# c and u projections with stationary weights, query weights ahead of the output weights, and the second token set's steps inside the first routing

## The chip, the cores and the metric

The kernel runs on the eight cores of one Trainium2 chip. Every core runs the same program on its own 64 of the 512 tokens. The metric is the device time of the slowest core, in microseconds (us). The cores exchange nothing.

## What is computed

A decoder block over 512 tokens of 1024 features, all in float32:

```python
xn = rms_norm(h, norm1_g)
cb, cc, cu, q, k, v, g_conv, g_attn = split(xn @ w_in)             # eight projections, 1024 wide each
y_conv = (cb * causal_dwconv3(cc * cu)) @ w_out_conv               # kernel of 3 taps over tokens
y_attn = diff_attention(rope(q), rope(k), v) @ w_out_attn
h = h + (sigmoid(g_conv) * y_conv + sigmoid(g_attn) * y_attn) @ w_o
xn = rms_norm(h, norm2_g)
query = xn @ w_q                                                   # 8 heads x 2 x 128
s1, s2 = query[..., 0, :] @ keys1.T, query[..., 1, :] @ keys2.T    # 128 keys each
experts = the 16 best of (16 best of s1) + (16 best of s2), of 16384, per head
h = h + sum over 8 heads x 16: gelu(xn . u[expert]) * softmax gate * v[expert]
out = rms_norm(h, final_norm_g)
```

The convolution of c times u over three tokens needs, besides a core's own 64 tokens, the two before them (the halo): 66 tokens.

## The kernel before

**Weights.** Each 1024 x 1024 matrix arrives in four chunks of 1.05 MB (`LOADS`, lines 73 to 75). SP issues them strictly in that order (`load`, line 431, and the loop at line 447). Most go through a ring of seven buffers (`RINGED`, `RING`): a chunk may be issued when the chunk seven places earlier has been used (`released`, line 395). The four ao chunks have buffers of their own (`late`) and are issued when the score maxima are done. The four wo chunks too (`wo`), issued when all eight products of rows under probabilities are done (`px_mm`, line 438). p0 and p1, the two halves of the product-key query weights, come last, in the ring. The eighth of them, p1's last, takes the buffer of p0's first.

**TensorE's order** is written out by hand (lines 1227 to 1473): key tiles (three float32r matmuls per step, lines 1149 to 1151), c and u in four parts, keys(5) after the second part and keys(6) after the last, turns of c*u, b, keys(7), q, gates, scores, transposed probabilities, rows under the probabilities (`rows_under`) with values between, then the tail. A c or u part (`project_part`, line 1121) has the 64 tokens stationary (128x64) and 512 weight columns moving; the two halves of the features go to partitions 0 to 63 and 64 to 127 of a bank, side by side. `project_halo` (line 1137) does the two halo tokens of both c and u with 2 stationary columns, four at a time side by side, into bank 0. The product c*u then has tokens on partitions and must be turned for the convolution: four transposes of `cu` (line 1245) and four matmuls of the halo rows against `ext` (line 1250), which ScalarE copies to `cuT` (line 619). The small product for lambda (line 1256, 2 moving columns) follows.

**The tail.** The 64 tokens are split in two sets of 32, and a feature row is spread over four partition quarters (`by_quarter`, line 1341). For a set: `attn_out` (ao), `mix_set` on VectorE, `turn_mixed`, `out_projection` (wo), `hidden_set` on VectorE (sum, turned hidden rows, inverse root, gained rows), `turn_hidden`, `sum_squares`, `unit_queries` (p0 or p1), `unit_keys`, and on VectorE `route`. There are four units, numbered by query half and set; `route(0)` finds the experts of unit 0: the first of them at line 1027, the next seven in `decode(0, 1, 8)`, then the other eight. `route(0)` stands ahead of `mix_set(1)` and `hidden_set(1)`. TensorE spreads the last gain rows ahead of attn_out (line 1428) into bank 7, and makes token rows (`token_rows`) after each unit_keys.

**Experts.** POOL gathers one expert of 128 partitions (u and v rows, 1.05 MB) at a time (`gather`, loop at line 518), 64 slots in all, into 19 buffers (`GSLOTS`): eight uv buffers, then the four wo buffers once wo is used, then seven ring buffers once p0 or p1 is used, then round again as the weighted sums release them. VectorE forms the dot products (`dot`, line 1062), ScalarE the gelu, VectorE the weights, TensorE the weighted sums (line 1469, recorded at line 1344).

```python
def released(name, part):
    if name == "k":
        return (kw_lo_done, 2 * part) if part else (k0_lo_done, K_PARTS)
    return w_used, USES.index((name, part)) + 1
...
elif name == "wo":
    if part == 0:
        sp.wait_ge(px_mm, DC)
elif RINGED.index((name, part)) >= RING:
    sp.wait_ge(*released(*RINGED[RINGED.index((name, part)) - RING]))
```

Of the kernel before, what the change touches and what calls it, by code (L numbers as in the profile page):

```python
# [23 lines left out]
ALU = mybir.AluOpType  # L24
# [56 lines left out]
DIAG_SET, IDENT_MADE, FOLD_MADE, FOLD4_MADE, PAIR_MADE, ONES_SET, RAMP_SET, EXT_MADE = range(1, 9)  # L81
KEY_BANKS = (7, 1, 3, 0)
RINGED = [load for load in LOADS if load[0] not in APART]
# [5 lines left out]
HALO_BANK = 0  # L89
# [6 lines left out]
UV_SLOTS = 8  # L96
GSLOTS = UV_SLOTS + CHUNKS + RING
# [5 lines left out]
CONST = {"sign": 1, "own_end": 1, "seen_end": 1, "ext_on": 1, "iota": TOPK, "cos": HD // 2, "sin": HD // 2}  # L103
MADE = {"ident": P, "fold": OWN, "fold4": TQ, "pair": P, "ext": P, "ones": P}
# [34 lines left out]
def decoder_block(nc, x_tok, x_first, x_rest, k_first, weights, consts, params, last_gain, rope_k, experts, out):  # L139
    ctx = ExitStack()  # L140
    with ctx:
# [3 lines left out]
        def space(stack):  # L145
# [60 lines left out]
        c_sb = a1("c_sb", [P, HALF])  # L206
        cu = a1("cu", [P, HALF])
        u_halo = a1("u_halo", [P, HALF])
        cu_halo = a1("cu_halo", [P, HALF])
# [3 lines left out]
        z_a = c_sb[:].rearrange("p (h j t) -> p h j t", h=2, j=J)  # L213
# [65 lines left out]
        uv = sb("uv", [P, UV_SLOTS - FIRST_SLOTS, 2 * D])  # L279
# [32 lines left out]
        halo_zero, c_out, halo_out, cu_ready, halo_ready = (  # L312
            sem("halo_zero"), sem("c_out"), sem("halo_out"), sem("cu_ready"), sem("halo_ready"))
        cuT_mm, cuT_out, b_out, bT_mm, bz_ready = (
            sem("cuT_mm"), sem("cuT_out"), sem("b_out"), sem("bT_mm"), sem("bz_ready"))
        o_sq, o_std, o_ready, oT_mm, attn_ready = sem("o_squares"), sem("o_std"), sem("o_ready"), sem("oT_mm"), sem("attn_ready")
        gates_out, mix_ready, mT_mm, mixT_ready = sem("gates_out"), sem("mix_ready"), sem("mT_mm"), sem("mixT_ready")
        wo_in = [sem(f"wo_landed{k}") for k in range(CHUNKS)]
# [24 lines left out]
        ext = made_sb[:, columns(MADE, "ext")]  # L343
# [3 lines left out]
        ext_on = const_sb[:, columns(CONST, "ext_on")]  # L347
# [14 lines left out]
        def chunk_in(name, part):  # L362

            if name == "wo":
                return wo[:, part]
            return late[:, part] if name == LATE else ring[:, RINGED.index((name, part)) % RING]

        P_SLOTS = [RINGED.index((name, part)) % RING for name, part in chunks("p0") + chunks("p1")]
        P_USE = [1, 1, 1, 3, 3, 3, 3]

        def uv_slot(s):

            n = s % GSLOTS
            if n < FIRST_SLOTS:
                return uv_first[:, n]
            if n < UV_SLOTS:
                return uv[:, n - FIRST_SLOTS]
            return wo[:, n - UV_SLOTS] if n < UV_SLOTS + CHUNKS else ring[:, P_SLOTS[n - UV_SLOTS - CHUNKS + 1]]

# [3 lines left out]
        def chunk_sem(name, part):  # L383
            if name == "wo":
                return wo_in[part]
            return late_in[part] if name == LATE else w_in[RINGED.index((name, part)) % RING]

        def landed(name, part):

            if name in APART:  # L390
                return chunk_sem(name, part), 16
# [38 lines left out]
        def _(sp):  # L430
            def load(name, part):
# [15 lines left out]
            for name, part in LOADS[1:]:  # L447
# [21 lines left out]
        def _(pool):  # L469
# [41 lines left out]
            pool.tensor_scalar(made["ext"], made["ident"], ext_on, None, ALU.mult).then_inc(tables_made, 1)  # L511
# [6 lines left out]
            for s in range(SLOTS - LAST):  # L518
# [7 lines left out]
                elif UV_SLOTS + CHUNKS <= s < GSLOTS:  # L526

                    pool.wait_ge(w_used, sec_done("p0" if P_USE[s - UV_SLOTS - CHUNKS] == 1 else "p1"))
# [15 lines left out]
        def _(act):  # L544
# [137 lines left out]
            def spread_rows():  # L682

                act.wait_ge(last_mm, 1)
                copy(rows_sb[:].rearrange("p r n -> p (r n)"), bank[:, 7]).then_inc(last_out, 1)
# [53 lines left out]
            spread_rows()  # L739
# [30 lines left out]
        def _(dve):  # L770
# [56 lines left out]
            def convolve():  # L827
# [5 lines left out]
                dve.wait_ge(cuT_out, 2)  # L833
# [67 lines left out]
            v.memset(cu_halo[:], 0.0).then_inc(halo_zero, 1)  # L901
# [65 lines left out]
            def hidden_set(k):  # L967
# [5 lines left out]
                for cols in PIECES:  # L973
                    v.tensor_tensor(h_sb[:, k, cols], bank[:, WO_BANK, cols], h_sb[:, k, cols], ALU.add).then_inc(h_ready, 1)
                for j in range(2):
# [594 lines left out]
```

## Time and profile before

| what | us |
|---|---|
| median of 3 runs (lowest, highest) | 409.04 (408.38, 409.93) |
| the profiled execution, its own time | 410.86 |
| its span on the slowest core, core 3 | 408.0 |
| spans of the other cores | 403.7 to 407.3 |
| TensorE busy | 261.8 (64%) |
| VectorE busy | 197.4 (48%) |
| ScalarE busy | 99.0 (24%) |
| DMA moved | 126.73 MB, mean 311 GB/s |

Of the DMA bytes, 67.11 MB are expert rows (queue q0) and 58.14 MB are weights and inputs (q1). Busy time of TensorE is modelled and its matmuls overlap, so its share is no measure of how full it is. A window row gives, for a stretch, each engine's busy time with its count of instructions, the clock granted to TensorE (1.00 is 2.4 GHz, 0.50 is 1.2 GHz), the share of the 16 DMA engines and what they moved. An f32 matmul call of the kernel appears as two load and two matmul records, a float32r one as one of each.

### The profile page before, as it was taken

Reading aid. Unit: us, or ns where it says so; the run is one execution under the profiler, and the core shown is the slowest. Engines: PE = TensorE matmul, PEld = TensorE weight load, DVE = VectorE, ACT = ScalarE, POOL = GpSimd, SP = SyncE. Lnnn points to the kernel's source line nnn. Section 1 sums busy time; section 2 is a strip of 40 time slices with the busy share of each in tenths; the row PEclk is TensorE's granted clock in tenths of the full one; section 3 lists DMA queues with packets and bytes.
Section 4 is the critical chain, followed back from the end, with each engine's and each line's share of the span. In section 5 each row is a group of like instructions: output and inputs, shape, how many; then the busy total and the mean of one; then the engine's idle time right before and its main releaser. Section 6 shows DMA issues by size and latency. Waiting matters only on the chain.

```text
span 408.0 us, 4847 instructions; the slowest of 8 cores (403.7 to 408.0 us)
## 1 busy us (share of the span) xinstructions
PE 261.8 (64%) x1880; PEld 132.7 (33%) x1880; DVE 197.4 (48%) x501; ACT 99.0 (24%) x189; POOL 91.0 (22%) x99
## 2 busy tenths in 40 slices
PE   7899999999989999656486825160623333123443
PEld 3686345453337774322242412020211111001111
DVE  2729962523750005014526049999973444444453
ACT  3776941421455123001011030112000000000003
POOL 3138000000000000001650035463684432230000
PEclk9999999999989999888596585556686565656555
DMA  7999999999999919994899999999999999999992
GB/s 221 305 313 344 342 334 326 330 341 333 340 338 341 341 35 284 317 345 174 265 320 343 343 340 334 344 333 341 330 331 330 339 328 343 345 336 333 341 319 84
DMA packets 19662, 126.73 MB, mean 311 GB/s; under 512 B 2452, under 2 KB 2836, under 8 KB 5304
## 3 DMA queue, kind: packets, MB, share of 16 engines
q0 software_dynamic: 9504, 67.11, 48.8%
q1 hardware_dynamic: 9272, 58.14, 42.8%
q10 hardware_dynamic: 864, 1.18, 0.9%
q8 instruction: 14, 0.23, 0.2%
q14 instruction: 8, 0.07, 0.1%
HBM read 126.17 MB, written 0.26 MB: 310 GB/s over the span
## 4 chain that ended last, share of the span: by engine, by line
PE 36%; DMA 33%; DVE 18%; issue 6%; ACT 4%; POOL 1%; SPq 1%; POOLq 0%; DVEq 0%; ACTq 0%
DMA ring<-in_weights 13%; DMA uv<-in_experts,last_rows 10%; DMA uv<-in_experts,expert 10%; PE bank L1128 10%; DVE junk_d L1070 8%; PE bank L1344 7%; PE bank L1149 5%; PE bank L1150 4%; PE bank L1151 4%; PE bank L1319 2%; PE bank L1144 2%; POOL uv L471 1%; DVE ms L861 1%; ACT sga L661 1%; PE bank L1156 1%
## 5 line engine op out<-in xcount | busy, mean ns | idle before, releaser
L1344 PE MATMUL bank<-ring,spread 128*32 128x256 f32 x168 | 19.3, 621 | 42.2 <-DVE spread L1081 42.2
L471 POOL DMA_INDIRECT uv_first<-in_experts,expert x8 | 9.4, 1170 | 163.8 <-DVE expert L1027 151.9
L1128 PE MATMUL bank<-ring,xT_own 128*64 128x512 f32 x192 | 43.4, 597 | 0.0
L730 ACT ACTIVATE hid<-dots,rs 128x4 f32<-128x4 f32 (+2 forms) x20 | 6.0, 299 | 134.7 <-DVE dots L1070 134.7
L1344 PE MATMUL bank<-uv,spread 128*32 128x256 f32 x184 | 20.8, 600 | 26.0 <-DVE spread L1081 25.0
L1070 DVE CUSTOM_DVE_ANT_0 junk_d<-ring,xd 128x1024 bf16<-128x1024 f32 x21 | 25.7, 1225 | 23.7 <-DMA ring<-in_experts,expert 23.0
L1070 DVE CUSTOM_DVE_ANT_0 junk_d<-uv,xd 128x1024 bf16<-128x1024 f32 x23 | 28.2, 1227 | 16.9 <-DMA uv<-in_experts,expert 14.6
L471 POOL DMA_INDIRECT ring<-in_experts,expert x21 | 22.9, 1090 | 48.9 <-PE bank L1344 44.9
L1344 PE MATMUL bank<-ring,hgT 128*32 128x256 f32 x256 | 22.3, 514 | 8.1 <-DMA ring<-in_weights 8.0
L1344 PE MATMUL bank<-wo,spread 128*32 128x256 f32 x96 | 10.9, 613 | 24.8 <-DVE spread L1081 24.8
L471 POOL DMA_INDIRECT uv<-in_experts,expert x21 | 23.3, 1107 | 13.3 <-PE bank L1344 8.7
L1344 PEld LDWEIGHTS bank<-ring,spread 128*32 128x32 f32 x168 | 7.1, 166 | 54.0 <-DVE spread L1081 47.0
L546 ACT ACTIVATE k_rot<-bank 32x512 f32<-32x512 f32 x32 | 18.9, 590 | 12.0 <-PE bank L1151 8.3
L1128 PEld LDWEIGHTS bank<-ring,xT_own 128*64 128x64 f32 x192 | 12.9, 136 | 25.6 <-issue 25.6
L1344 PEld LDWEIGHTS bank<-uv,spread 128*32 128x32 f32 x184 | 7.2, 154 | 38.6 <-DVE spread L1081 30.9
L781 DVE TENSOR_SCALAR ms_eps<-stat 128x4 f32<-128x4 f32 x2 | 0.3, 170 | 38.5 <-ACT junk_a L677 34.0
L1070 DVE CUSTOM_DVE_ANT_0 junk_d<-wo,xd 128x1024 bf16<-128x1024 f32 x12 | 14.7, 1226 | 7.6 <-DMA wo<-in_experts,expert 6.8
L1344 PE MATMUL bank<-uv_first,spread 128*32 128x256 f32 x64 | 7.2, 560 | 15.3 <-DVE spread L1081 15.3
L471 POOL DMA_INDIRECT wo<-in_experts,expert x12 | 13.5, 1124 | 14.9 <-PE bank L1344 12.6
L1344 PEld LDWEIGHTS bank<-ring,hgT 128*32 128x32 f32 x256 | 9.7, 144 | 19.1 <-DMA ring<-in_weights 9.4
L1344 PEld LDWEIGHTS bank<-wo,spread 128*32 128x32 f32 x96 | 4.0, 163 | 30.8 <-DVE spread L1081 27.0
L1070 DVE CUSTOM_DVE_ANT_0 junk_d<-uv_first,xd 128x1024 bf16<-128x1024 f32 x8 | 9.8, 1226 | 8.0 <-DMA uv_first<-in_experts,expert 7.5
(236 smaller groups left out, 512.9 us busy)
## 6 DMA issues: line engine op xcount, KB each, us to landing
ring<-in_weights SPq DMA_DIRECT2D x42, 1024.0 KB, 15.2
late<-in_weights SPq DMA_DIRECT2D x4, 1024.0 KB, 20.7
wo<-in_weights SPq DMA_DIRECT2D x4, 1024.0 KB, 11.2
x_sb<-in_x_tok SPq DMA_DIRECT2D x4, 512.0 KB, 17.5
xT_raw<-in_x_rest SPq DMA_DIRECT2D x3, 512.0 KB, 9.7
ring<-in_k_first ACTq DMA_DIRECT2D x4, 256.0 KB, 9.4
ring<-in_weights SPq DMA_DIRECT2D x2, 512.0 KB, 15.4
xT_raw<-in_x_first SPq DMA_DIRECT2D x2, 256.0 KB, 4.1
```

Of the source, the lines that this page charges most:

```text
L471: pool.indirect_dma_start(out=dst, out_offset=None, in_=table, in_offset=bass.IndirectOffsetOnAxis(ap=rows, axis=0)).then_inc(landed, 16)
L546: return act.activation(dst, src, ACT.Copy, **kw)
L661: act.activation(sga[at_quarter(g), k], bank[at:at + TQ, 2, g % 2 * QW:(g % 2 + 1) * QW], ACT.Sigmoid)\
L730: act.activation(hid[:, slots[0]:slots[-1] + 1], dots[:, slots[0]:slots[-1] + 1], ACT.Gelu, scale=rs_2[:, set_of(slots[0]):set_of(slots[0] ...
L1070: v.tensor_tensor_reduce(junk_d[:], uv_slot(s)[:, 0:D], xd[:, set_of(s)], 1.0, 0.0, ALU.mult, ALU.add, accum_out=dots[:, s:s + 1]).then_in ...
L1128: last = pe.matmul(bank[half * OWN:(half + 1) * OWN, b], lhs(2 * part + c), w[:, c, half], start=fresh and part == 0 and c == 0, stop=part ...
L1144: last = pe.matmul(bank[at:at + HALO, HALO_BANK], xT_own[:, 2 * part + c, OWN:EXT], w[:, c, half], start=part == 0 and c == 0, stop=part = ...
L1149: pe.matmul(dst, a_hi, b_hi, start=start, stop=False)
L1150: pe.matmul(dst, a_hi, b_lo, start=False, stop=False)
L1151: return pe.matmul(dst, a_lo, b_hi, start=False, stop=stop)
L1319: last = pe.matmul(turned(2)[half * OWN:(half + 1) * OWN, j], pxT[:, c, head_cols(half * J + j)], w[:, c % 2, half, j], start=c == 0 and j ...
L1344: last = pe.matmul(bank[at_quarter(g), b, 0:QW], lhs, w[:, g * QW:(g + 1) * QW], start=start, stop=stop)
```

## The change

It does three things. First, c and u are computed with a 128 x 128 block of the weights stationary and the 66 tokens (own and halo) moving (`project_turned`), each half of the features in its own bank; the results have features on partitions already, so the turns, the halo products, `ext` and the copies to `cuT` go, and VectorE writes the product straight into `cuT`. Each c or u part is now 16 calls instead of 4, plus none for the halo. Second, SP issues p0 ahead of wo (`ISSUED`), and p1's last chunk (`ENDMOST`) has a buffer of its own, made of one uv buffer; it is the last of the 19 gather slots. Third, on VectorE mix_set(1) goes ahead of route(0), and the second set's sum, turned rows and root go between the steps of route(0); the gained rows of both sets follow it. The gain rows' product moves behind turn_mixed(1) into bank 5, both token rows behind unit_keys(1), and ScalarE's order follows.

```diff
@@ constants, orders, slots
-RINGED = [load for load in LOADS if load[0] not in APART]
+ENDMOST = ("p1", CHUNKS - 1)
+RINGED = [load for load in LOADS if load[0] not in APART and load != ENDMOST]
+ISSUED = [load for load in LOADS if load[0] not in ("wo", "p1")] + chunks("wo") + chunks("p1")
-HALO_BANK = 0
+C_BANKS = (4, 0)
+U_BANKS = (6, 7)
-UV_SLOTS = 8
-GSLOTS = UV_SLOTS + CHUNKS + RING
+UV_SLOTS = 7
+GSLOTS = UV_SLOTS + CHUNKS + RING + 1
-        uv = sb("uv", [P, UV_SLOTS - FIRST_SLOTS, 2 * D])
+        uv = sb("uv", [P, UV_SLOTS - FIRST_SLOTS + 1, 2 * D])
@@ block.sync
+                elif (name, part) == ENDMOST:
+                    sp.wait_ge(k_mm, KT)
-            for name, part in LOADS[1:]:
+            for name, part in ISSUED[1:]:
@@ block.gpsimd
-            pool.tensor_scalar(made["ext"], made["ident"], ext_on, None, ALU.mult).then_inc(tables_made, 1)
@@ block.scalar
             act.wait_ge(w_used, sec_done("u"))
-            copy(c_sb[:], bank[:, 4]).then_inc(c_out, 1)
             for half in range(2):
-                at = half * OWN
-                copy(u_halo[at:at + HALO], bank[at + OWN // 2:at + OWN // 2 + HALO, HALO_BANK]).then_inc(halo_out, 1)
-
-            act.wait_ge(cuT_mm, 1)
-            for b, src, dst in ((4, slice(0, OWN), slice(HALO, EXT)), (5, slice(0, HALO), slice(0, HALO))):
-                copy(cuT[:, :, :, dst].rearrange("p h j t -> p j h t"),
-                     bank[:, b].rearrange("p (j h t) -> p j h t", j=J, h=2)[:, :, :, src]).then_inc(cuT_out, 1)
+                copy(c_sb[:, half * J * EXT:(half + 1) * J * EXT], bank[:, C_BANKS[half], 0:J * EXT]).then_inc(c_out, 1)
+
@@ order of ScalarE after attention
-            spread_rows()
             mixed_turned(0)
             mean_root(0)
             routing(0)
-            x_rows(0)
             mixed_turned(1)
+            spread_rows()
             mean_root(1)
             routing(1)
+            x_rows(0)
             x_rows(1)
@@ block.vector
-            v.memset(cu_halo[:], 0.0).then_inc(halo_zero, 1)
             dve.wait_ge(w_used, sec_done("u"))
-            dve.wait_ge(c_out, 1)
-            v.tensor_tensor(cu[:], bank[:, 6], c_sb[:], ALU.mult).then_inc(cu_ready, 1)
-            dve.wait_ge(halo_out, 2)
-            dve.wait_ge(halo_zero, 1)
             for half in range(2):
-                at = slice(half * OWN, half * OWN + HALO)
-                v.tensor_tensor(cu_halo[at], bank[at, HALO_BANK], u_halo[at], ALU.mult).then_inc(halo_ready, 1)
+                dve.wait_ge(c_out, half + 1)
+                u_part = bank[:, U_BANKS[half], 0:J * EXT].rearrange("p (j t) -> p j t", j=J)
+                c_part = c_sb[:, half * J * EXT:(half + 1) * J * EXT].rearrange("p (j t) -> p j t", j=J)
+                v.tensor_tensor(cuT[:, half, :, HALO:EXT], u_part[:, :, 0:OWN], c_part[:, :, 0:OWN], ALU.mult)\
+                    .then_inc(cu_ready, 1)
+                v.scalar_tensor_tensor(cuT[:, half, :, 0:HALO], u_part[:, :, OWN:EXT], halo_on, c_part[:, :, OWN:EXT],
+                                       ALU.mult, ALU.mult).then_inc(cu_ready, 1)
@@ route (hidden_set is cut into hidden_added, hidden_turned, hidden_root and gained)
                 if u == 0:
                     decode(u, 1, 8)
+                    hidden_added(1)
                 own.after(v.match_replace(cand2[:], cval[:, 0:8], sums, LOW))
                 own.after(v.max(cval[:, 8:16], cand2[:]))
+                if u == 0:
+                    hidden_turned(1)
                 own.after(v.max_index(cidx[:, 8:16], cval[:, 8:16], cand2[:]))
+                if u == 0:
+                    hidden_root(1)
                 decode(u, 8 if u == 0 else 0, TOPK)
...
             mix_set(0)
-            hidden_set(0)
+            hidden_added(0)
+            hidden_turned(0)
+            hidden_root(0)
+            mix_set(1)
             route(0)
-            mix_set(1)
-            hidden_set(1)
+            gained(0)
+            gained(1)
             route(1)
@@ block.tensor
-            def project_halo(part):
...
+            def project_turned(name, part, half):
+                pe.wait_ge(*landed(name, part))
+                b = (C_BANKS if name == "c" else U_BANKS)[half]
+                w = chunk_in(name, part).rearrange("p (c h j n) -> p c h j n", c=2, h=2, j=J)
                 for c in range(2):
+                    for j in range(J):
+                        last = pe.matmul(bank[:, b, j * EXT:(j + 1) * EXT], w[:, c, half, j], xT_own[:, 2 * part + c],
+                                         start=part == 0 and c == 0 and j == 0,
+                                         stop=part == CHUNKS - 1 and c == 1 and j == J - 1)
+                return last
...
             for part in range(CHUNKS):
-                project_part("c", part, 4, own_x)
-                project_part("u", part, 6, own_x)
+                project_turned("c", part, 0)
+                project_turned("u", part, 0)
+                if part == 0:
+                    pe.wait_ge(rope_ready, 2)
+                project_turned("u", part, 1)
                 if part == 0:
                     pe.wait_ge(k_ready, 1)
-                project_halo(part)
+                project_turned("c", part, 1).then_inc(w_used, 2)
                 if part == 1:
                     keys(5)
             keys(6)
-            pe.wait_ge(cu_ready, 1)
-            turn(4, cu)
...
+            pe.wait_ge(cu_ready, 4)
             pe.wait_ge(lam_dot, 1)
...
             unit_keys(0)
-            token_rows(0)
 
             turn_mixed(1)
+            pe.wait_ge(last_in, 16)
+            pe.matmul(bank[:, 5], last_row[:, 0:P], last_row[:, P:P + 2 * QW], start=True, stop=True).then_inc(last_mm, 1)
             pe.wait_ge(h_ready, 2)
             out_projection(1).then_inc(w_used, CHUNKS)
             turn_hidden(1)
             sum_squares(1)
             unit_queries(1).then_inc(w_used, CHUNKS)
+            pe.wait_ge(last_out, 1)
             unit_keys(1)
+            token_rows(0)
             token_rows(1)
```

## Rows read from the trace of the kernel before

**Rows 1.** The page: DMA's busy tenths and GB/s in 40 slices of 10.2 us.
```profile
DMA  7999999999999919994899999999999999999992
GB/s 221 305 313 344 342 334 326 330 341 333 340 338 341 341 35 284 317 345 174 265 320 343 343 340 334 344 333 341 330 331 330 339 328 343 345 336 333 341 319 84
```

**Rows 2.** Windows, core 3: length, busy us (x) per engine, PEclk, DMA share, GB/s.
```profile
37.90:48.70 10.80, 10.80 (x65) 2.75 (x64) 9.71 (x18) 8.84 (x12) 1.50 (x1) 1.00 1.00 346
...
143.30:152.60 9.30, 9.30 (x85) 7.42 (x82) 0.00 (x0) 1.96 (x3) 0.00 (x0) 1.00 0.06 17
152.60:169.20 16.60, 12.08 (x140) 5.42 (x137) 6.30 (x21) 3.63 (x13) 0.00 (x0) 1.00 0.99 295
169.20:188.70 19.50, 14.74 (x161) 7.16 (x162) 2.20 (x10) 1.64 (x5) 0.00 (x0) 0.74 0.98 338
188.70:194.40 5.70, 1.61 (x11) 0.69 (x9) 5.18 (x28) 1.09 (x2) 1.18 (x1) 0.96 0.02 9
194.40:401.50 207.10, 85.76 (x800) 35.95 (x803) 117.08 (x315) 21.28 (x50) 72.38 (x65) 0.62 0.98 330
```

**Rows 3.** Cores 1 and 4: spans, and first routing step (core 1 first).
```profile
core 1: 403.8 us, clock 0.787
...
core 4: 407.0 us, clock 0.792
...
L1014 DVE MAX8 tval<-bank x8: 281/288/300, 186.0 to 271.3; 128x8 f32<-128x128 f32 x8
...
L1014 DVE MAX8 tval<-bank x8: 280/288/299, 189.5 to 275.4; 128x8 f32<-128x128 f32 x8
```

**Rows 4.** Timeline, core 3: start us, us, engine, line, operation [idle before <-releaser].
```profile
169.17 3.72 PE L1344 MATMUL bank<-wo,mixT 128*32 128x256 f32 x40 [3.71 <-DMA wo<-in_weights]
...
175.59 1.07 PE L1344 MATMUL bank<-ring,hgT 128*32 128x256 f32 x16 [0.16 <-DVE hgT L977]
...
181.43 4.50 PE L1344 MATMUL bank<-ring,hgT 128*32 128x256 f32 x40 [2.41 <-DMA ring<-in_weights]
...
189.02 0.50 DVE L1014 MAX8 tval<-bank 128x8 f32<-128x128 f32 x2 [11.60 <-PE bank L1412]
...
207.35 3.66 PE L1344 MATMUL bank<-ring,hgT 128*32 128x256 f32 x64
```

**Rows 5.** Timeline of SP's DMA queue, core 3.
```profile
59.96 0.33 SPq L441 DMA_DIRECT2D ring<-in_weights  x1
...
118.95 2.24 SPq L441 DMA_DIRECT2D late<-in_weights  x4
...
151.12 2.22 SPq L441 DMA_DIRECT2D wo<-in_weights  x4
```

**Rows 6.** Chain that ended last, in order of time, core 3: start us, us, what.
```profile
38.00 3.58 PE bank L1128 x16
...
41.58 1.83 PE bank L1144 x16
...
49.25 0.23 PE bank L1150
...
70.99 0.44 PE bank L1156 x4
...
71.42 0.89 PE bank L1250 x8
...
211.07 11.50 DMA ring<-in_weights
```

**Rows 7.** Timeline of TensorE's weight loads, 70.5 to 72.9 us, core 3.
```profile
71.15 0.97 PEld L1250 LDWEIGHTS bank<-made_sb,cu_halo 128*128 128x128 f32 x8
...
72.25 0.29 PEld L1256 LDWEIGHTS bank<-lam_p,made_sb 64*128 64x128 f32 x2
```

**Rows 8.** Loads of one key product, and its window, core 3.
```profile
228.93 0.93 PEld L1412 LDWEIGHTS bank<-param_sb,pqT 128*128 128x128 f32 x4 [0.87 <-ACT pqT L546]
...
228.90:230.10 1.20, 1.17 (x7) 0.94 (x7) 0.00 (x0) 0.00 (x0) 0.00 (x0) 0.50 1.00 355
```

More of the change, by code:

```diff
@@ L346, in decoder_block @@
         seen_end = const_sb[:, columns(CONST, "seen_end")]
-        ext_on = const_sb[:, columns(CONST, "ext_on")]
+        halo_on = const_sb[:, columns(CONST, "halo_on")]
         iota = const_sb[:, columns(CONST, "iota")]
@@ L365, in chunk_in @@
                 return wo[:, part]
+            if (name, part) == ENDMOST:
+                return uv[:, UV_SLOTS - FIRST_SLOTS]
             return late[:, part] if name == LATE else ring[:, RINGED.index((name, part)) % RING]
-        P_SLOTS = [RINGED.index((name, part)) % RING for name, part in chunks("p0") + chunks("p1")]
-        P_USE = [1, 1, 1, 3, 3, 3, 3]
+        P_SLOTS = [RINGED.index((name, part)) % RING for name, part in chunks("p0") + chunks("p1", range(CHUNKS - 1))]
         def uv_slot(s):
@@ L377, in uv_slot @@
                 return uv[:, n - FIRST_SLOTS]
-            return wo[:, n - UV_SLOTS] if n < UV_SLOTS + CHUNKS else ring[:, P_SLOTS[n - UV_SLOTS - CHUNKS + 1]]
+            if n < UV_SLOTS + CHUNKS:
+                return wo[:, n - UV_SLOTS]
+            return ring[:, P_SLOTS[n - UV_SLOTS - CHUNKS]] if n < GSLOTS - 1 else chunk_in(*ENDMOST)
         def set_of(s):
@@ L385, in chunk_sem @@
                 return wo_in[part]
+            if (name, part) == ENDMOST:
+                return endmost_in
             return late_in[part] if name == LATE else w_in[RINGED.index((name, part)) % RING]
         def landed(name, part):
-            if name in APART:
+            if name in APART or (name, part) == ENDMOST:
                 return chunk_sem(name, part), 16
@@ L684, in spread_rows @@
                 act.wait_ge(last_mm, 1)
-                copy(rows_sb[:].rearrange("p r n -> p (r n)"), bank[:, 7]).then_inc(last_out, 1)
+                copy(rows_sb[:].rearrange("p r n -> p (r n)"), bank[:, 5]).then_inc(last_out, 1)
             def mixed_turned(k):
@@ L1129, in project_part @@
                                          start=fresh and part == 0 and c == 0, stop=part == CHUNKS - 1 and c == 1)
-                if name not in "cu":
-                    last.then_inc(w_used, 1)
+                last.then_inc(w_used, 1)
             def project(name, b, lhs, fresh=True):
@@ L1135, in project @@
                     project_part(name, part, b, lhs, fresh)
-            def project_halo(part):
-                w_c, w_u = (chunk_in(n, part).rearrange("p (c h n) -> p c h n", c=2, h=2) for n in "cu")
+            def project_turned(name, part, half):
+                pe.wait_ge(*landed(name, part))
+                b = (C_BANKS if name == "c" else U_BANKS)[half]
+                w = chunk_in(name, part).rearrange("p (c h j n) -> p c h j n", c=2, h=2, j=J)
                 for c in range(2):
-                    for k, (w, half) in enumerate(((w_c, 0), (w_u, 0), (w_c, 1), (w_u, 1))):
-                        at = k * OWN // 2
-                        last = pe.matmul(bank[at:at + HALO, HALO_BANK], xT_own[:, 2 * part + c, OWN:EXT], w[:, c, half],
-                                         start=part == 0 and c == 0, stop=part == CHUNKS - 1 and c == 1)
-                last.then_inc(w_used, 2)
+                    for j in range(J):
[3 more added lines that the diff above has]
+                return last
             def three(dst, a_hi, a_lo, b_hi, b_lo, start, stop):
@@ L1243, in _ @@
             keys(6)
-            pe.wait_ge(cu_ready, 1)
-            turn(4, cu)
-            pe.wait_ge(halo_ready, 2)
-            pe.wait_ge(tables_made, EXT_MADE)
-            pe.wait_ge(k_ready, 5)
-            for j in range(J):
-                last = pe.matmul(bank[:, 5, j * P:(j + 1) * P], cu_halo[:, j * P:(j + 1) * P], ext,
-                                 start=True, stop=True)
-            last.then_inc(cuT_mm, 1)
+            pe.wait_ge(cu_ready, 4)
             pe.wait_ge(lam_dot, 1)
             pe.wait_ge(tables_made, ONES_SET)
-            pe.wait_ge(rope_ready, 2)
             pe.matmul(bank[:, 7, 0:2], ones, lam_p[:], start=True, stop=True).then_inc(lam_mm, 1)
@@ L1425, in token_rows @@
                         pe.wait_ge(xd_mm, 2 * k + 1)
-            pe.wait_ge(last_in, 16)
-            pe.matmul(bank[:, 7], last_row[:, 0:P], last_row[:, P:P + 2 * QW], start=True, stop=True).then_inc(last_mm, 1)
             pe.wait_ge(attn_ready, 1)
@@ L1495, in constants @@
         "own_end": (at + 1).astype(f)[:, None], "seen_end": np.full((P, 1), (core + 1) * OWN, f),
-        "ext_on": ((at < HALO) & (core > 0)).astype(f)[:, None],
+        "halo_on": np.full((P, 1), core > 0, f),
         "iota": np.tile(np.arange(TOPK, dtype=f), (P, 1)),
```

37 lines of the change are left out of this document (17 added, 20 removed).

## The prediction, made before the changed kernel ran

> **What bounds the kernel now.** I read the page's slices first. DMA stands at 9 tenths or more nearly everywhere, at 330 to 345 GB/s, and dips at two places [rows 1]. The windows cut there show two holes: 9.3 us at 17 GB/s (143.3 to 152.6) and 5.7 us at 9 GB/s (188.7 to 194.4). From 194.4 to 401.5 DMA is 98% busy at 330 GB/s, and that stretch is the gather of 64 expert rows per token, 1.05 MB a slot, 3.2 us each [rows 2]. So the kernel has two parts. Up to the first gathers a chain of TensorE work and weight loads sets the time; after them only DMA does. Their joint is the start of the first routing. Core by core the span follows it: core 1 starts routing at 186.0 and spans 403.8, core 4 at 189.5 and 407.0, 217.8 and 217.5 us later [rows 3]; core 3 starts at 189.02 and ends at 408.0, 219.0 later [rows 4]. What routing starts earlier, the end gains; and what is taken out of the DMA stream behind it, too.
>
> The chain and SP's queue tell what makes the holes. SP loads in order. After the four ao chunks (118.95) it waits for the last rows-under-probabilities product, until 151.12, and only then issues wo and behind it p0 [rows 5]. DMA runs dry at 143.3. The first query product then starts at 175.59, but its last p0 chunk lands at 181.43 [rows 4]. The last p1 chunk is issued only when p0's first slot is free, at 211.07, into the middle of the gathers [rows 6].
>
> **The c and u products.** Now each of four parts takes 3.58 + 1.83 us, and two turns 0.44 + 0.89 us [rows 6]: 4 x 5.41 + 1.33 = 22.97 us, all in TensorE's own chain. The change makes 4 parts x 4 x 8 = 128 calls with a 128x128 stationary operand and 66 moving columns. An f32 call is two load/matmul pairs (the halo's four calls show x8), so 256 pairs. No row has 66 columns. With 128 moving columns eight loads start within 0.97 - 0.19 us, 0.111 each; with 2 columns two loads of 184 ns take 0.29, so they start 0.11 apart [rows 7]. The pace is the same on both sides of 66: it is set by the load. I take 0.111: 28.4 us, **+5.45 us**. The bounds are the column-bound price (first rival) and the half-clock price (second).
> The Trainium skill (TensorEngine Tiling (Array Packing), When to Use Tiling) advises swapping operands and tiling columns when at most 64 moving columns are left, which is how the kernel before treats its 64 tokens; by it the change gives up a factor of two on c and u. The rows put the same loss at a quarter only, because the halo's products and the turns go.
>
> Waits in that stage. The rope wait ahead of u's second half and the key wait come when VectorE has had 3.6 us or more since the stage began, the time of two groups; I cost them at nothing (bound: 1 us). Behind the stage, ScalarE's copies and VectorE's four products (about 2 us by today's copy and product of 0.6 to 0.7 us) lie under the next key tile; without that cover they would cost those 2 us, since lambda and all of b queue behind the wait. The slots of c and u come back 1.7 us later per part. DMA has moved 19.0 MB by 61.2 us (six slices of 10.2 us [rows 1]); issued by then are 19.3 MB, the next chunks now come at 59.96 [rows 5], and will at 65. So DMA idles some 3 us there. That is not on the path: the consumers are 5.45 us later too.
>
> **p0 ahead of wo.** px done: 151.12 + 5.45 = 156.6. The late chunks land at 143.3 + 3 = 146.3. p0's chunks wait for co1, v0, v1 and v2, which TensorE releases at about 126, 138, 146 and 153.5. The first three fill the hole, 146.3 to 155.8; the fourth runs to 158.9, so it holds wo back by 2.3 us: this is the price of the order. Today wo's last chunk lands at 169.17 [rows 4], 16.6 us after DMA resumes, in which 295 GB/s moved 4.9 MB [rows 2]. At 330 GB/s without the restart that is 14.9: 173.8. The first query product starts 6.42 us later, as now (169.17 to 175.59): 180.2. It no longer waits for p0. Its 64 matmuls take 3.66 at full clock [rows 4]: 183.9; remaining product, transposes and keys 2.5 us: routing starts at **186.4**, against 189.02: **-2.6 us**.
>
> **p1's last chunk** has its own buffer, leaves SP with the others at about 161 and lands by 184.5 (158.9 + 8.4 MB at 330). It leaves the gathers' stream: 1.05 MB, **-3.2 us**. One slot fewer in uv, one more at the end: 19 slots as before. The ring stays at seven.
>
> **Second set inside the first route.** mix_set(1) needs the last ao product; its four pieces of 0.3 us lie beside transposes and keys. The second set's root and turns stand behind the first decode, so slots 1 to 7 are asked for as before; slots 8 on wait for them, a few us, while seven slots hold 22 us of DMA work. Waits of VectorE for the second out-projection (3.7 to 5.6 us on TensorE, started as routing starts; the first decode ends 5.7 us after it) cost nothing at the end. The gain row's product and token rows move behind unit_keys(1); their reader, the dot products, starts at 240 now and is not late. All that comes earlier here (dots by some 20 us) falls under the gathers. **0 us**.
>
> Sum: -2.6 - 3.2 = **-5.8 us**. Check by DMA's idle time: holes of 15.0 us and 1.8 us lost to the slow restart now; after it 3 us plus 7.5 (weights end 184.3, first gather bytes at 186.4 + 5.4). Difference 6.3. The profiled execution took 410.86 us for a span of 408.0, 1.8 above the median 409.04; I take the difference from the median: **403.2 us**. The terms' own bounds: wo landing 2.2 earlier (no straggling) or 3.2 later (as 18.05 us after px now), queries at half clock +2.3. That is 401.0 to 408.7.
>
> **Rival 1, columns set the pace.** A key matmul passes 512 columns per 0.23 us [rows 6]; an f32 instruction passes its own twice, so 66 take 0.059 us: 256 of them 15.0 us, 8.0 less than now. Then px ends at 143.1, DMA never runs dry before wo, wo lands at 143.3 + 12.6 + 14.9 = 170.8, routing starts at 183.4: -5.6 - 3.2, **400.2 us**. For it: loads overlap matmuls. Against it: the 2-column row. The Trainium skill (TensorE: Matmul & The Clock Gate, Back-to-back issue gap) gives N/2.4 + 2.5 ns for an isolated warm matmul, 57.5 ns for 132 passes, which is this rival; the 2-column row disagrees. Chance 0.08.
>
> **Rival 2, slower: the clock falls in c and u.** The array then streams columns in half of the time only, and no row here shows such a stretch; all of today's c and u runs at 1.00 [rows 2]. Where TensorE ran sparsely the clock was at half, and four such loads took 0.93 us, 0.20 apart [rows 8]. 256 x 0.20 = 51 us, +28.5. px at 179.6, wo lands 18.05 later, routing at 210: +21, less 3.2: **427 us**. It decides from a pace of 0.134 us on, where the shift (11.3 us) eats both gains; between 0.111 and that the gain shrinks one for one. Against it: TensorE never stops there. Chance 0.08.
>
> **Rival 3, the joint doesn't move.** wo straggles as now and the clock is still low after the wait for it (rows show 0.74 from 169.2 to 188.7 [rows 2]): routing at 189 to 191.5, only p1's 3.2 us or less is left: **407.5 us**. Chance 0.14. Unnamed: 0.04, half of it slower.
>
> **How the numbers follow.** Forecast 0.66, rivals 0.08, 0.08, 0.14. A measurement here can tell about 0.5% (2 us) from no change. Faster than that: forecast and rival 1, 0.74. Within: rival 3, 0.14. Slower: rival 2 and the clock's partial cases, 0.12. The range takes the forecast's bounds and rivals 1 and 3: 399.5 to 408.5.
>
> **What would show it.** Two-load spacing of 0.11 us in c and u at clock 1.00, stage 28 us; DMA busy from 146 to 184; wo before p1 with the query product running its 64 matmuls in one piece; no weight chunk after 165; route start near 186.4 and span less route start near 215. Wrong if the spacing is over 0.134, or if routing starts after 192.

## The result, and the profile after

The changed kernel takes 408.48 us (median; lowest 407.21) beside 409.6 for the kernel before in the same comparison: ratio **0.997 (0.9962 to 0.9979)**. That is a gain of about 1.2 us where 5.8 were forecast. The number lies at the very edge of the range (408.5), and the forecast's case did not come: most of the gain is missing. Here and below a time is the median of all executions, while a ratio leaves out those in which part of the chip ran some 4% slower, as either kernel has them, so that the two need not match to the last digit.

The profiled execution took 410.45 us for a span of 407.3 us on core 3. The page's slices (10.2 us each), beside [rows 1]:

```profile
PEclk9999999999999999959979765555565555566555
DMA  6999994999999999994499999999999999999992
GB/s 202 288 326 335 329 344 158 284 334 342 327 337 345 344 341 338 332 350 160 170 287 338 333 343 338 344 335 338 342 330 334 336 336 342 345 336 340 340 322 101
```

The hole of slice 15 (35 GB/s in rows 1) is gone. A new one stands in slice 7 (158 GB/s, 61 to 71 us), inside the c and u products, with a weak slice behind it (284 against 330). The groups of the new products on the same page (line, engine, operation, count | busy, mean ns of one | idle before):

```profile
L1160 PEld LDWEIGHTS bank<-xT_own,ring 128*128 128x128 f32 x256 | 28.9, 192 | 0.2
L1160 PE MATMUL bank<-xT_own,ring 128*128 128x66 f32 x256 | 28.8, 275 | 0.0
```

256 pairs in 2 x 14.24 us of the chain are 0.111 us each, the forecast pace. Windows of core 3 (length, busy us (x) per engine, PEclk, DMA share, GB/s): the two halves of the stage, the steps of the new hole, the stretch up to wo and the weights' end, the clock around the wait for wo, and the gathers.

```profile
39.20:53.50 14.30, 14.30 (x130) 14.30 (x129) 13.23 (x21) 11.33 (x16) 0.00 (x0) 1.00 1.00 340
59.00:73.30 14.30, 14.30 (x130) 14.30 (x129) 4.25 (x5) 4.36 (x6) 0.00 (x0) 1.00 0.61 199
62.00:64.00 2.00, 2.00 (x21) 2.00 (x19) 1.97 (x4) 1.50 (x2) 0.00 (x0) 1.00 0.44 180
64.00:66.00 2.00, 2.00 (x21) 2.00 (x19) 1.80 (x2) 0.00 (x0) 0.00 (x0) 1.00 0.02 8
66.00:68.00 2.00, 2.00 (x21) 2.00 (x20) 0.00 (x0) 0.00 (x0) 0.00 (x0) 1.00 0.00 0
70.00:80.00 10.00, 10.00 (x62) 8.16 (x63) 4.39 (x9) 2.74 (x6) 0.00 (x0) 1.00 0.99 279
127.00:158.00 31.00, 30.57 (x219) 23.70 (x220) 0.00 (x0) 10.00 (x19) 0.00 (x0) 1.00 0.99 342
```
```profile
173.00:179.20 6.20, 1.40 (x17) 0.21 (x9) 0.00 (x0) 0.00 (x0) 0.00 (x0) 0.57 0.99 338
179.20:184.30 5.10, 5.10 (x52) 2.43 (x56) 0.49 (x2) 0.02 (x1) 0.00 (x0) 0.52 1.00 357
184.30:190.00 5.70, 5.54 (x100) 3.24 (x96) 1.29 (x7) 0.75 (x3) 0.00 (x0) 1.00 0.61 226
```
```profile
187.50:196.50 9.00, 8.53 (x130) 4.72 (x126) 5.06 (x28) 1.90 (x5) 1.17 (x1) 1.00 0.07 29
196.50:400.00 203.50, 78.48 (x754) 32.66 (x746) 117.47 (x314) 20.37 (x49) 72.75 (x65) 0.60 0.98 330
```

The array was never without work in the stage and its clock never fell (PEclk 1.00). DMA did run dry, from about 64 to 68 us. From 127 to 158 us it is full, where [rows 2] showed 9.3 us at 17 GB/s.

SP's DMA queue, core 3 (start us, us, line, what is loaded, count), to hold beside [rows 5]:

```profile
66.18 43.16 SPq L447 DMA_DIRECT2D ring<-in_weights  x17
...
126.60 27.36 SPq L447 DMA_DIRECT2D ring<-in_weights  x4
156.56 2.16 SPq L447 DMA_DIRECT2D wo<-in_weights  x4
158.76 3.47 SPq L447 DMA_DIRECT2D ring<-in_weights  x3
162.28 0.78 SPq L447 DMA_DIRECT2D uv<-in_weights  x1
```

wo is issued at 156.56 (forecast 156.6), behind all four p0 chunks, and no weight chunk is issued after 163. The timeline of core 3, TensorE and then VectorE's first routing step, beside [rows 4]:

```profile
175.14 1.08 PE L1354 MATMUL bank<-wo,mixT 128*32 128x256 f32 x8 [1.82 <-DMA wo<-in_weights]
179.19 4.49 PE L1354 MATMUL bank<-wo,mixT 128*32 128x256 f32 x40 [2.98 <-DMA wo<-in_weights]
...
186.34 3.66 PE L1354 MATMUL bank<-ring,hgT 128*32 128x256 f32 x64 [0.16 <-DVE hgT L979]
...
192.45 0.50 DVE L1022 MAX8 tval<-bank 128x8 f32<-128x128 f32 x2 [0.38 <-PE bank L1419]
```

The query product is in one piece, as meant. But wo's last chunk lands at 179.19 instead of 173.8, and routing starts at **192.45**: 6 us after the forecast's 186.4, 3.4 us after before's 189.02, and past the 192 that the prediction had named as a sign of being wrong. The chain of waits says the same in one row (start us, us, what):

```profile
158.20 20.95 DMA wo<-in_weights
```

Behind the start of routing, 214.85 us are left (407.3 - 192.45), against 219.0 before: the second gain is whole. So the span of core 3 changes by 3.4 - 4.1 = -0.7 us. Core 3 is the slowest core of both executions, and both its terms are above the average. Averaged over the eight cores, routing starts 1.8 us later (187.84 before, 189.65 after), what is left behind it shrinks by 3.4 us (218.0 to 214.6), and the span by 1.65 us.

**Where wo's 5.4 us come from.** Slices 1 to 8 of the two pages sum to 2515 before and 2266 after: times 10.2 us, 2.5 MB or 7.5 us of the stream are missing by 81 us, 1 us of it in the first six slices and 6.5 us in the hole and the weak slice. The forecast had 3 us. Counted up to wo's issue, 48.5 MB have passed, where the forecast implies 49.95 (everything queued ahead of wo, 50.7 MB, less 2.3 us at 330 GB/s): 1.45 MB, 4.3 us. Core 3 had moved least; the eight cores average 48.9 MB. When wo's last piece is used 56.1 MB have passed, where 50.7 and its 4.9 make 55.6: 0.5 MB more of p1, 1.4 us. Together that makes 5.7 us, where 5.4 are to be explained. The query product then starts 7.15 us after wo, not 6.42, because the 40 waiting matmuls run at 0.52 of the clock, in 4.49 us (3.72 in [rows 4]): 0.7 us. On the other cores this costs more: over all eight these matmuls take 4.39 us on average, and 2.95 before, where five cores ran them in 2.37.

### The profile page after: what moved, and what is told of

It is laid out like the page before. It is cut to its first block, busy times and chain, and to the rows that moved or that the text cites. A ratio compares the mean times of both kernels' runs of the same rounds, so it can differ in the third digit from the quotient of the medians.

```text
span 407.3 us, 5077 instructions; the slowest of 8 cores (401.6 to 407.3 us)
## 1 busy us (share of the span) xinstructions
PE 260.5 (64%) x1996; PEld 153.3 (38%) x1996; DVE 196.3 (48%) x501; ACT 96.8 (24%) x186; POOL 90.6 (22%) x98
## 4 chain that ended last, share of the span: by engine, by line
PE 39%; DMA 38%; DVE 12%; ACT 4%; issue 4%; POOL 2%; SPq 0%; ACTq 0%; DVEq 0%
DMA uv<-in_experts,last_rows 11%; DMA uv<-in_experts,expert 11%; DMA wo<-in_experts,expert 8%; PE bank L1160 7%; PE bank L1354 7%; DMA wo<-in_weights 5%; PE bank L1144 5%; PE bank L1166 4%; DVE junk_d L1083 4%; PE bank L1168 4%; PE bank L1167 4%; DMA param_sb<-in_params 2%; PE bank L1329 2%; POOL uv L477 1%; PE bank L1196 1%
## 5 line engine op out<-in xcount | busy, mean ns | idle before, releaser
L477 POOL DMA_INDIRECT uv_first<-in_experts,expert x8 | 10.7, 1335 | 169.2 <-DVE expert L1035 156.5
L1160 PEld LDWEIGHTS bank<-xT_own,ring 128*128 128x128 f32 x256 | 28.9, 192 | 0.2
L1160 PE MATMUL bank<-xT_own,ring 128*128 128x66 f32 x256 | 28.8, 275 | 0.0
L1144 PE MATMUL bank<-ring,xT_own 128*64 128x512 f32 x128 | 28.8, 597 | 0.0
L1354 PE MATMUL bank<-uv_first,spread 128*32 128x256 f32 x64 | 8.1, 631 | 16.0 <-DVE spread L1094 16.0
L1354 PE MATMUL bank<-wo,mixT 128*32 128x256 f32 x128 | 10.5, 477 | 7.7 <-DMA wo<-in_weights 7.7
L1144 PEld LDWEIGHTS bank<-ring,xT_own 128*64 128x64 f32 x128 | 8.7, 136 | 16.3 <-issue 16.0
```

Source lines behind the costliest of these rows:

```text
L477: pool.indirect_dma_start(out=dst, out_offset=None, in_=table, in_offset=bass.IndirectOffsetOnAxis(ap=rows, axis=0)).then_inc(landed, 16)
L1144: last = pe.matmul(bank[half * OWN:(half + 1) * OWN, b], lhs(2 * part + c), w[:, c, half], start=fresh and part == 0 and c == 0, stop=part ...
L1160: last = pe.matmul(bank[:, b, j * EXT:(j + 1) * EXT], w[:, c, half, j], xT_own[:, 2 * part + c], start=part == 0 and c == 0 and j == 0, st ...
L1354: last = pe.matmul(bank[at_quarter(g), b, 0:QW], lhs, w[:, g * QW:(g + 1) * QW], start=start, stop=stop)
```

## The experiments

**Theory A**, after the result: once p0 is ahead of wo, DMA is full from the c and u stage to wo, so every byte not moved in that stage and every byte put ahead of wo delays routing. **Rivals**: wo shares its bandwidth with p1 behind it; the third part of the change costs something; the turned products cost by TensorE's time alone. The letters in the expectations are explained there. Each ratio is against the kernel before on the same chip. "Mean start" is the start of routing averaged over the eight cores of the profiled execution: 187.84 before, 189.65 after. It stands for one execution of each kernel.

### The parts of the change, alone and undone

`cu_only`: only the first part, c and u turned; order, p1's chunk and route as before.

> Only the first part of the change (c and u with stationary weights), everything else as before. Theory A (the new form adds 5.4 us to TensorE's chain, and the slots that it releases late leave DMA idle; before, the hole ahead of wo swallows that idle time): wo is issued at 156.5, its last chunk lands some 18 us later as now (174.5), routing starts at 194.4 instead of 189.0, time up 5.4 us, ratio 1.013; DMA shows a hole of 4 to 6 us within c and u, and the hole ahead of wo shrinks but stays. Theory B (the turned form is nearly free at the end, the loss of the change lies in the weight queue's order): ratio 1.000 to 1.005.

Measured 414.01 us, 1.012 (1.0085 to 1.0155), mean start 192.4. The first part alone costs 5 us, near theory A's 1.013; routing starts 4.6 us later, where A had 5.4. Its page shows both holes at once, the new one at 123 GB/s and the old one shrunk to two slices of 198 and 143 (35 in [rows 1]).

`old_cu`: the opposite, the first part undone and the other two kept.

> The change with its first part undone: c, u, halo and turns as before, p0 ahead of wo, p1's last chunk in its own buffer, second set inside the first route. Theory A (wo was late because the weight stream was held up: some 7 us of idle DMA within c and u, and one p0 chunk ahead of wo): DMA never idles before wo, p0's last chunk is through at 156, wo's last lands at 171 (20 us after it is issued), routing starts at 183.5, time down 10 us from before, ratio 0.976. Theory B (wo was late because p0's and p1's chunks, more of them outstanding at once, share the DMA engines with it): wo still lands 22.6 us after px is done, 173.7, routing starts at 187, ratio 0.984.

Measured 402.44 us, 0.9827 (0.9796 to 0.9857), mean start 184.7. The turned products cost 0.997 / 0.9827, **1.5% or 5.9 us**, as much as their TensorE time grew (5.5 us); without them the order and the chunk bring 7 us. On core 6, wo is issued at 150.47 and its last piece is used at 172.82. Of the two ratios that were expected, 0.976 and 0.984, theory B's was nearer; the mean start, 184.7, is nearer to theory A's 183.5 than to B's 187. `p1_held` below decides between them.

`no_route`: the third part undone, the second set's steps behind the first route as before.

> The changed kernel with its third part undone: mix_set(1) and the second set's steps after route(0), the gain rows ahead of ao, token rows after each unit_keys, as before. Theory A (all this lies under the gathers): routing starts as in the changed kernel or 0.1 us earlier, span less routing start stays within 1 us of 214.5, ratio 0.995 to 0.999. Rival (the second set's earlier steps bring the later gathers forward): the ratio rises above 1.002.

Measured 408.95 us, 0.9977 (0.9962 to 0.9991), beside 0.997 after. The third part is worth nothing that can be measured.

`endmost_ring`: p1's last chunk back in the ring, as the kernel before has it.

```
-ENDMOST = ("p1", CHUNKS - 1)
-RINGED = [load for load in LOADS if load[0] not in APART and load != ENDMOST]
+RINGED = [load for load in LOADS if load[0] not in APART]
-UV_SLOTS = 7
-GSLOTS = UV_SLOTS + CHUNKS + RING + 1
+UV_SLOTS = 8
+GSLOTS = UV_SLOTS + CHUNKS + RING
...
```

> The changed kernel with p1's last chunk back in the ring: issued only when p0's first buffer is free, eight uv slots again. Theory A: the chunk enters the gathers' stream after the second set's queries, the end is 3.2 us later with routing started as in the changed kernel, ratio 1.005. Rival (it finds DMA idle between the last weight and the first gathers, since second queries are early now): less than 1 us, ratio 0.997 to 0.999.

Measured 410.97 us, 1.0047 (1.0029 to 1.0065); 1.0047 / 0.997 is 0.8%, 3.2 us. SP's queue (core 2) shows the chunk's late issue again, as in [rows 6]: its four issues take until 204.6.

```profile
158.42 46.17 SPq L438 DMA_DIRECT2D ring<-in_weights  x4
```

`wo_first`: SP's order as before (wo ahead of p0), all else changed.

```
-ISSUED = [load for load in LOADS if load[0] not in ("wo", "p1")] + chunks("wo") + chunks("p1")
+ISSUED = LOADS
```

> The changed kernel with SP's order as before: wo, then p0, then p1 (p1's last chunk keeps its own buffer, c and u are turned). Theory A (p0 behind wo makes the first query product wait for p0's last chunk): wo lands 17.5 us after its issue (174), the query product waits for p0, routing starts at 193 to 194.5, the end is 214.5 later, ratio 1.003 to 1.005. Rival (the order of the queue makes no difference while all the same bytes come before the first product of queries): 0.997.

Measured 410.99 us, 1.0054 (1.0037 to 1.0071), mean start 192.5. The hole ahead of wo is back (slices of 234 and 103 GB/s) and the query product waits for p0 again. So the new order pays: 1.0054 / 0.997 is 0.8%.

### The order: how much of p0 belongs ahead of wo

`split`: p0's fourth chunk behind wo.

```
-ISSUED = [load for load in LOADS if load[0] not in ("wo", "p1")] + chunks("wo") + chunks("p1")
+LATER = chunks("p0", range(3, CHUNKS))
+ISSUED = [load for load in LOADS if load[0] not in ("wo", "p1") and load not in LATER] + chunks("wo") + LATER + chunks("p1")
```

> The changed kernel with p0's fourth chunk issued behind wo instead of ahead of it. Theory A: wo lands 3.1 us earlier (176), the first query product still has its chunk in time, routing starts at 189.3 instead of 192.4, time down 3.1 us from the changed kernel, ratio to before 0.989. Theory B (sharing): the same number of chunks is outstanding, wo lands as in the changed kernel, ratio 0.997.

Measured 404.44 us, 0.9891 (0.9853 to 0.9929), mean start 184.4. Over the eight cores wo's last piece is used 16.7 us after wo's issue, where it was 20.0. The query product still runs in one piece, so that the chunk wasn't late where it now stands. Timeline of core 5, the slowest, and of core 1:

```profile
174.52 4.05 PE L1355 MATMUL bank<-wo,mixT 128*32 128x256 f32 x40 [1.68 <-DMA wo<-in_weights]
180.94 3.66 PE L1355 MATMUL bank<-ring,hgT 128*32 128x256 f32 x64 [0.16 <-DVE hgT L980]
```
```profile
171.30 2.37 PE L1355 MATMUL bank<-wo,mixT 128*32 128x256 f32 x40 [2.04 <-DMA wo<-in_weights]
```

The chunk ahead of wo costs 0.8% by the ratios (3.2 us) and 5.2 us by the mean starts of one execution each, where the forecast had 2.3. Of the 5.2 us, wo's later last piece makes 3.3. Another 1.4 is the clock: the 40 matmuls behind that piece take 2.98 us on average in `split` (2.37 on five cores, as on core 1) and 4.39 after.

`split2`: p0's third and fourth chunk behind wo (the range above from 2).

> The changed kernel with p0's third and fourth chunks behind wo. Theory A: DMA has just run out of p0's first two when wo is issued, wo lands 17.3 us after its issue as in split or up to 1 us earlier, the last p0 chunk lands as in split, before the first query product ends its first half; ratio to before 0.985 to 0.990.

Measured 403.94 us, 0.9877 (0.9849 to 0.9905), mean start 184.8: no different from `split`. A short hole ahead of wo comes back (a slice of 185 GB/s), and that takes back what moving the second chunk gives.

`old_cu_split`: both, c and u as before and p0's fourth chunk behind wo.

> Both: c and u as before, and p0's fourth chunk issued behind wo. Theory A: wo starts at 153 and lands by 168, routing starts at 180.5, time down 13 us from before, ratio 0.968. Theory B: wo shares with p0's fourth and p1's chunks and lands at 173, routing at 187, ratio 0.984.

Measured 399.34 us, **0.9753** (0.9712 to 0.9794), the fastest kernel here, mean start 180.06. The start is where theory A put it (180.5), but the ratio lies midway between the two that were expected (0.968 and 0.984): 10 us are gained where A had 13. Its page and the timeline of its core 6:

```profile
GB/s 190 293 333 339 343 341 266 319 336 349 341 337 345 343 344 319 321 343 199 264 303 346 342 343 339 338 346 344 331 319 328 343 338 342 343 338 340 343 330 109
```
```profile
169.31 4.49 PE L1372 MATMUL bank<-wo,mixT 128*32 128x256 f32 x40 [1.83 <-DMA wo<-in_weights]
...
176.90 3.66 PE L1372 MATMUL bank<-ring,hgT 128*32 128x256 f32 x64 [0.15 <-DVE hgT L991]
```

Slice 7 stands at 266 instead of 158 GB/s and no hole is left ahead of wo (319, 321). The two corrections nearly add up: 0.9827 x 0.9891 / 0.997 is 0.975.

### Is it the bytes, the idle time, or the sharing?

`p1_held`: SP issues p1 only when all of wo has landed.

```
+                if (name, part) == ("p1", 0):
+                    sp.wait_ge(wo_in[CHUNKS - 1], 16)
```

> The changed kernel with p1's chunks issued only when wo's last chunk has landed. Theory A (wo waits its turn behind bytes already queued): wo lands at most 1 to 2.4 us earlier (the bytes of p1 that pass before wo's last piece), ratio 0.992 to 0.997. Theory B (p1's four chunks behind wo take part of its bandwidth): wo lands 17 to 18 us after its issue instead of 22.6, routing starts 5 us earlier, ratio 0.985.

Measured 409.03 us, 0.9967 (0.9949 to 0.9985); wo's last piece is used 21.8 us after its issue on the slowest core (22.63 after), and 19.6 us on average over the eight (20.0 after). **The sharing falls**: with nothing behind wo it comes only 0.4 to 0.8 us sooner, less even than the 1 to 2.4 of theory A, and not 5. What delays it is ahead of it.

The bytes say the same. Up to the use of wo's last piece, the cores have moved 51.1 to 51.6 MB in the kernel before (no p0 chunk ahead of wo), 53.4 to 53.6 in `split2` (two ahead), 54.4 to 54.8 in `split` (three) and 55.4 to 56.2 after (four): about one chunk of 1.05 MB for each chunk ahead. In `old_cu` it is 55.5 to 56.4, as after. From 80 us to that moment DMA's share is 0.98 or more in every window of 5 us and more of core 3 after, so what was not moved by 80 us comes out as time.

`held_b2`: `old_cu`, but b's third chunk is issued only when all of c and u is used. It puts the idle time in without the longer products.

```
+                if (name, part) == ("b", 2):
+                    sp.wait_ge(w_used, sec_done("u"))
```

> The kernel old_cu (c and u as before, the rest changed), with one wait more on SP's queue: b's third chunk is issued only when all of c and u is used, 5.4 us later than its slot is free. No TensorE work is added. Theory A (with p0 ahead of wo the weight stream is bound by its bytes, so idle time of DMA early on comes out as a later wo): DMA idles 4 to 5.5 us around 62 to 67, px is done as in old_cu, wo's last chunk lands 4 to 5 us later, ratio to before 0.993 to 0.996 (old_cu had 0.983). Rival (only TensorE's chain counts): 0.983.

Measured 408.27 us, 0.9976 (0.996 to 0.9993), 1.5% above `old_cu`. Windows of core 3, `old_cu` first:

```profile
60.00:80.00 20.00, 20.00 (x110) 9.74 (x102) 9.45 (x13) 6.26 (x11) 0.00 (x0) 1.00 0.96 318
```
```profile
60.00:80.00 20.00, 20.00 (x104) 9.95 (x103) 8.63 (x13) 6.59 (x12) 0.00 (x0) 1.00 0.71 244
```

TensorE is busy throughout in both, but 20 us times 74 GB/s, 1.5 MB or 4.4 us of transfers, are gone. On this core wo is issued at 150.34 (150.81 in `old_cu`), so TensorE's chain is no longer, yet wo's last piece is used at 173.33 instead of 170.35. Cores 0, 5 and 6 are like it (on all four TensorE waits 0.6 to 1.2 us for ring chunks, yet wo is issued at 149.9 to 150.4, no later than in `old_cu`): over these four cores routing starts 2.1 us later than in `old_cu`, and that is the price of the idle time by itself. On the other four (1, 2, 4 and 7) TensorE also waits 2.2 to 2.9 us for ring chunks between 70 and 150 us, where `old_cu` has no such wait; they use wo's last piece at 176.3 to 177.5, and set the time. So idle DMA inside the stage, with TensorE's work unchanged, moves routing back by about 2.1 us (0.6 to 3.2 on the four cores, one execution), and with the waits that it brings costs as much as the turned products do. It was expected at 0.993 to 0.996: the wait of the ring's next consumers came on top, which the turned products, busy longer themselves, don't have.

`early_release`: the new products, but c's halves first, so that each part's c slot is given back half a part sooner.

```
 project_turned("c", part, 0)
+project_turned("c", part, 1).then_inc(w_used, 1)
 project_turned("u", part, 0)
-project_turned("u", part, 1)
-project_turned("c", part, 1).then_inc(w_used, 2)
+project_turned("u", part, 1).then_inc(w_used, 1)
```

(The two waits of part 0 stay ahead of their products.)

> The changed kernel, but each part does c's two halves first and gives c's slot back, then u's two halves: the same matmuls, c's chunk free 3.6 us earlier. Theory A (wo is late because DMA idles within c and u for want of free slots): the idle stretch there shrinks from 5.5 to about 2 us, px is done as before at 156.5, wo's last chunk lands 3 us earlier, time down 3 us from the changed kernel, ratio to before 0.989. Rival (only TensorE's chain and the chunks ahead count): 0.997 as the changed kernel.

Measured 408.03 us, 0.9968 (0.9951 to 0.9984), mean start 189.0. **A's number was missed.** The hole did shrink: slice 7 stands at 224 GB/s. But DMA then stopped where it had not. Windows of core 4:

```profile
82.00:86.00 4.00, 4.00 (x21) 1.19 (x17) 1.71 (x3) 0.00 (x0) 0.00 (x0) 1.00 0.83 287
...
94.00:98.00 4.00, 4.00 (x22) 1.33 (x20) 1.98 (x3) 0.18 (x1) 0.00 (x0) 1.00 0.86 276
```

The same windows after have shares of 1.00 and 350 and 360 GB/s. A ring chunk can be issued only when the one seven places before it is used. DMA that had lost less in the stage met the ring's limit later. Over the eight cores it moved 0.8 MB more than after between 60 and 80 us (5.6 against 4.8) and 0.9 MB less between 80 and 130 us (15.8 against 16.7), so that the bytes moved by wo's issue are 49.0 MB against 48.9. The mean start is 0.6 us earlier than after; but `no_route` and `endmost_ring`, which leave this stage alone, have 189.1 and 189.4 in their executions, so that the 0.6 us prove nothing. Theory A is thereby mended: the bytes moved by wo's issue are bound by TensorE's releases as well, and an idle stretch can't be taken out at one place alone. Whether a deeper ring would do it wasn't tried.

`early_split`: `early_release` and `split` together.

> The changed kernel with both: p0's fourth chunk behind wo, and c's slots given back before u's halves. In early_release DMA's idle stretch within c and u shrank, but two new ones came at 80 to 85 and 95 to 100 us, as the ring allows DMA to be only seven chunks ahead of TensorE. So I expect no more than from split alone: 0.986 to 0.990. If the idle stretch within c and u counted by itself, it would be 0.982.

Measured 405.54 us, 0.9884 (0.9837 to 0.9931), mean start 186.1: no more than `split` alone.

## Why the prediction was right and wrong

**c and u, +5.45 us: right.** 0.111 us a pair at clock 1.00, 28.48 us in all, wo issued at 156.56 against 156.6. Rivals 1 and 2 fall: neither the columns (0.059 us) nor a falling clock set the pace. The Trainium skill (TensorE: Matmul & The Clock Gate, LDWEIGHTS (loading the stationary operand)) puts a load of P columns at P / 1.2 ns, 107 ns for 128, which this trace bears out within 4% as the pace of the stream. The 57.5 ns of rival 1, an estimate from its section Back-to-back issue gap for an isolated matmul of 132 passes, is not the pace of this stream of pairs.

**"So DMA idles some 3 us there. That is not on the path": this is the step that failed**, with the price of the order that stands on it. The stage lost 6.5 us of transfers (core 3). b's third chunk was issued at 66.18, 1.2 us after the forecast 65; the bytes ahead of it had run out by 64; first bytes came 2.1 us after the issue; and the next 10 us moved 279 GB/s instead of 335, which is 1.7 us more. And "the consumers are 5.45 us later too" held for the next keys, but not for wo. In the kernel before, the hole ahead of wo swallowed such losses, and the same change fills this hole with p0. From then on wo waits for bytes, not for its issue. By the forecast's own terms the turned products should have moved routing by 2.9 us (to 186.4, from the 183.5 that theory A gives for `old_cu`), as p0's chunks cover the rest of their 5.45; the mean starts differ by 4.95 (189.65 and 184.7). The 2 us between are near the 2.1 that `held_b2` shows for idle time by itself.

**p0's fourth chunk, 2.3 us: mis-sized.** "They fill the hole until 155.8; the fourth runs to 158.9" took the stream 4.3 us too far ahead. So p0 ran to about 163, and the chunk cost 3.2 us (ratios) to 5.2 us (mean starts): 3.3 as a later wo, and 1.4 through the clock, a price that the forecast had not given it. The 14.9 us for wo behind it were 1.4 short. The bound of 3.2 us later, taken from "18.05 us after px now", was too low: 22.63 - 17.2 is 5.4.

**From wo to routing, 6.42 + 3.66 + 2.5 us:** 7.15 + 3.66 + 2.45. The query product ran in one piece at full clock, as said. The clock's fall came earlier, in the wait for wo (0.57), and the 40 matmuls behind it ran at 0.52: 0.7 us on core 3, 1.4 on average over the cores.

**p1's last chunk, -3.2 us: right.** 214.85 us behind the start of routing ("near 215"), and 3.2 us by `endmost_ring`. The 4.1 us that the span gained there are core 3's; over the eight cores it is 3.4.

**Second set inside the first route, 0 us: right** (`no_route`). The first dot products do start 12.7 us earlier (227.59 against 240.26; the prediction had some 20), under gathers that don't end earlier for it.

**Rival 3** ("the joint doesn't move", 407.5 us) was nearest in size, for other reasons: wo straggled not "as now", 18.05 us, but 22.63, and the joint moved back by 3.4 us. Its low clock did come, behind the wait for wo. With the measured terms of core 3, -2.6 + 4.3 + 1.4 + 0.7 gives +3.8 for the joint, 3.4 measured; less 3.2 to 4.1, nothing is left but some tenths. Averaged over the cores it is +1.8 - 3.4 = -1.6 us, beside 1.2 in the medians.

**Sum of the parts by the runs:** turned products +1.2 to 1.5%, new order -0.8%, p1's chunk -0.8%, third part nothing. Two good parts are eaten by the first. Left out, and with p0's fourth chunk behind wo, they make 2.5%.

## What to carry to other kernels

Before calling a loss "not on the path", say which hole swallows it, and look whether the same change fills that hole. Where a transfer is put ahead of another into a hole, count bytes, all that must have passed when the later one lands, rather than adding up holes; and weigh each chunk alone: none ahead was 0.8% slower here than four, the fourth cost 3 us, and two did as well as three. A ring ties the loader to its consumer: lengthen one stage and the loader stops in it; release a slot sooner and it stops further on.

## What the runs showed of the hardware beyond that

- An unbroken stretch of f32 load and matmul pairs with 66 moving columns kept the granted clock at 1.00 (2.4 GHz) for twice 14.3 us.
- Behind waits of 2 to 3 us for wo, with groups of 8 matmuls between them, the same 40 matmuls take 2.37 us on some cores (full clock) and 4.49 on others (0.52 on core 3).
- Restart of a dry DMA queue: on core 3 the first bytes came 2.1 us after the issue (66.18, bytes from 68.25 on), on core 1 about 1 us (64.72, none until 65.5, bytes in 65.5 to 66). The Trainium skill (DMA: Bandwidth & Descriptors, Latency and other measured facts) has about 0.6 us to the first byte; both waits here were longer.
- After the restart the rate isn't the same for all cores. In 68.2 to 72 us, cores 1 and 7, which restarted first, moved 405 and 423 GB/s, and cores 3 and 6, which restarted last, 289 and 250. In 72 to 80 us all stood at 282 to 303, below the 330 to 345 of a full stream. What sets this wasn't tried.
- wo's last piece is used when 56.1 MB have passed, though only 54.9 MB are queued up to its end: 1.2 MB of what is queued behind it is in first (0.5 to 1.2 over the cores). With p1 held back (`p1_held`) it is used at 55.0 MB, but hardly sooner.
